# A hybrid decoder layer on eight cores: earlier x tiles in the prologue, and the later norms transposed by transfers with u set by VectorE

## The chip, the cores and the metric

The kernel runs on one Trainium2 chip with 8 cores. Each core works alone on two of the 16 batch rows. Every core has TensorE (PE, with its weight load PEld), VectorE (DVE), ScalarE (ACT), GpSimd (POOL) and SyncE (SP), which here only issues transfers. Each takes its instructions in order and waits on semaphores. The metric is the device time of the slowest core in microseconds, lower is better.

## The reference

For each batch row, x is 2048 tokens by 1024 channels, and the layer is

```
c_act = silu(c);  mod = c_act @ w_mod + b_mod           # nine vectors of 1024 per batch row
u = rms_norm(h, g_ffn1) * (1 + sc1) + sh1
h = h + 0.5 * (1 + gt1) * ((silu(u @ w1) * (u @ w3)) @ w2)          # FFN 1, hidden width 2816
u = rms_norm(h, g_mix) * (1 + sc2) + sh2
h = h + (1 + gt2) * token_mixing(u)   # dilated attention and gated linear attention, gated merge
u = rms_norm(h, g_ffn2) * (1 + sc3) + sh3
h = h + 0.5 * (1 + gt3) * (swiglu FFN 2 of u)
```

All of it is in 32 bit; the kernel multiplies in bf16 and adds up in 32 bit.

## The kernel before

h, the residual of one batch row, stays in on-chip memory as 16 tiles of 128 tokens by 1024 channels. u is the normed and modulated input of the matmuls, held transposed: channels on the partitions, 2048 tokens along. It is made in four quarters of 512 tokens, and a quarter comes from four tiles of h. A layer number l is 0 for FFN 1, 1 for the mixing and 2 for FFN 2; b is the batch row on the core (0 or 1).

**Norm.** For each tile, ScalarE squares the tile and sums it (`nsq`). For four tiles together ScalarE takes a logarithm and an exponential (`nrr`), which belong to another function table than silu. VectorE scales the tile into a bf16 buffer (`nmul`, tile `xs`, one of four buffers of tmp). Then the tile is transposed. For l = 0 TensorE does it: `turn` issues eight transposes of 128x128 into PSUM. For l = 1 and 2 SP issues one transposing transfer from the buffer straight into u (`tr`). Last, `uset` applies scale and shift for two channel groups at a time, i = 0 to 3; i = 0 and 2 are done by ScalarE, i = 1 and 3 by VectorE, from PSUM for l = 0, in place in u otherwise. A quarter has four `uset` jobs of two instructions.

**FFN.** The hidden width is cut in 22 slices of 128, in rounds of 6, 4, 6 and 6. For a slice f and a quarter ts, `a` is 8 matmuls of u with w1, `b` is 8 with w3; ScalarE takes silu of `a`, VectorE multiplies it with `b` out of PSUM (`g`). At the end of a round `o` multiplies by w2 and VectorE adds it to h. In the first round the order is quarters 0 and 1 with the first pair of slices, then with the second pair, then quarter 2, then 3.

**Weights.** One load brings 1 MB into one of two staging buffers, and GpSimd casts it. The load for a buffer waits for the cast that last read it. A pair of slices needs two loads, w1 and w3.

**Prologue.** x0 to x3 are loaded first (512 KB each), then eight matrices of w_mod (1 MB each) that give shift and scale of the first norm. Their casts to bf16 are shared by VectorE and ScalarE, and small matmuls (`mod`) and additions (`modset`) follow. Then come the first weights and the rest of x.

**Order.** The order on every engine is fixed before the run by a planner: jobs have assumed durations, what they wait for, and buffers they take and free. It starts, time by time, the job that can start first; between jobs that can start at the same time the class decides (`cls`, 0 ahead of 1), then the time at which they became ready. TensorE's dense matmuls are a stream with a look ahead of 10 jobs; `turn` is outside the stream. Where the planner's durations differ from the chip's, an engine waits in its fixed order.

**The end of FFN 2 of batch row 0.** When a tile of h is final, SP stores it to y, loads x of batch row 1 into the same place, and the first norm of batch row 1 follows, between the matmuls of the last round.

Of the kernel before, what the change touches and what calls it, by code (L numbers as in the profile page):

```python
# [17 lines left out]
TS = 512  # L18
# [274 lines left out]
def lay_out():  # L293
# [44 lines left out]
    def norm(l, b, tt, after):  # L338
        g = tt // 4
        J("ACT", ("nsq", l, b, tt), 1.06, after, takes=[("xs", ("xs", l, b, tt))], cls=1)  # L340
        if tt % 4 == 3:
            J("ACT", ("nrr", l, b, g), 0.5, [("nsq", l, b, t) for t in range(tt - 3, tt + 1)], cls=1)
            for t in range(tt - 3, tt + 1):
                J("DVE", ("nmul", l, b, t), 0.85, [("nrr", l, b, g)], cls=1)
                if l:
                    J("SP", ("tr", l, b, t), 1.3, [("nmul", l, b, t)], frees=[("xs", l, b, t)])
                else:
                    J("PE", ("turn", l, b, t), 0.46, [("nmul", l, b, t), ("turn", l, b, t - 1) if t % 4 else None],
                      takes=[("hi", ("turn", l, b, g, i)) for i in range(4)] if t % 4 == 0 else [], frees=[("xs", l, b, t)])
            for i in range(4):  # L350
                if l:
                    J("DVE" if i % 2 else "ACT", ("uset", l, b, g, i), 0.65 if i % 2 else 1.42, [("tr", l, b, t) for t in range(tt - 3, tt + 1)] +
                      [("modA", l), ("modset", 12 * l + i)], cls=1)
                else:
                    J("DVE" if i % 2 else "ACT", ("uset", l, b, g, i), 0.9 if i % 2 else 1.35, [("turn", l, b, tt), ("modA", l), ("modset", i)],
                      frees=[("turn", l, b, g, i)], cls=1)
# [21 lines left out]
    def ffn(l, b):  # L378
# [5 lines left out]
        def pair(f):  # L384
            for k in ("w1", "w3"):
                ask((k, l, b, f), ring="wffn")
# [30 lines left out]
        for r, (f0, nf) in enumerate(ROUNDS):  # L417
            pairs = range(f0, f0 + nf, 2)
            if r == 0:
                pair(0)  # L420
                if first:
                    for tt in range(4, 8):
                        J("SP", ("x", 0, tt), 1.85, [("load", ("w1", 0, 0, 0))])
                pair(2)
                if first:
                    for tt in range(8, 16):
                        J("SP", ("x", 0, tt), 1.85, [("load", ("w3", 0, 0, 2))])
                    for tt in range(16):
                        norm(0, 0, tt, [("x", 0, tt)])
                for ts in ((0, 1), (2,), (3,)):  # L430
                    for p in (0, 2):
                        for t in ts:
                            ab(p, t)
                            ab(p + 1, t)
                pair(4)
                if first:
                    for t in range(8, 12):
                        ask(("wmod", t), ring="wffn")
                        mod(t)
                    rows(0, 0)  # L440
                w2(0)
                for ts in range(4):
                    ab(4, ts)
                    ab(5, ts)
            elif r < LAST:
                for k, f in enumerate(pairs):
                    pair(f)
                    if k == 0:
                        w2(r)
                    for ts in range(4):  # L450
                        ab(f, ts)
                        ab(f + 1, ts)
                    if first:
                        for _ in range(2):
                            t = back.pop(0)
                            ask(("wmod", t), ring="wffn")
                            mod(t)
            else:
                for f in pairs:
                    pair(f)  # L460
                w2(r)
                for ts in range(4):
                    for f in range(f0, f0 + nf):
                        ab(f, ts)
                    for tt in range(4 * ts, 4 * ts + 4):
                        o(r, tt)
                    if first:
                        for t in back[4 * ts:4 * ts + 4]:
                            ask(("wmod", t), ring="wffn")
                            mod(t)  # L470
            if r < LAST:
                for tt in range(16):
                    o(r, tt)
# [219 lines left out]
def emit(nc, pl, first):  # L693
# [29 lines left out]
    with es:  # L723
# [46 lines left out]
            c2=lambda b, s, i: ev["T"](b, s, "bank", i), c3=lambda *k: ev["onm"](*k), on=lambda *k: ev["onl"](*k),  # L770
            gr=lambda *k: ev["sg"](*k), ga=lambda *k: ev["tha"](*k), gg=lambda *k: ev["thb"](*k),
            wba=lambda *k: ev["ma"](*k), wbg=lambda *k: ev["mb2"](*k), wo=lambda *k: ev["hadd"]("wo", *k),
            xs=lambda l, b, tt: turned(l, b, tt) if l else ev["ps"]("turn", l, b, tt), bt=lambda *k: ev["ex"](*k),
            r32=lambda *k: ev["qkn"](*k),
            af=lambda *k: ev["afin"](*k, 1), et=lambda *k: ev["qd"](*k), bk=lambda *k: ev["kd"](*k),
            rs=lambda *k: ev["onm"](*k, 1), th=lambda w, *k: ev["ma" if w == "a" else "mb2"](*k),
# [5 lines left out]
        def turned(l, b, tt):  # L782
            return landed["t%d" % (pl.place[("xs", l, b, tt)][1] - 4)](l, b, tt)
# [134 lines left out]
        def _(eng):  # L918
# [4 lines left out]

            def uready(l, b, ts, parts=range(4)):
                for i in parts:
                    q.wait_ge(*(ev["uact"] if i % 2 == 0 else ev["udve"])(l, b, ts, i))

            def dense(job, wv, cols, ts, l, b):
                gone(q, *job)
# [247 lines left out]
        def _(eng):  # L1177
            q = Waiter(eng)

            def act(out, in_, func, bias=0.0, scale=1.0, accum_out=None):  # L1180
                return eng.activation(out=out, in_=in_, func=func, bias=bias, scale=scale, accum_out=accum_out)  # L1181
# [18 lines left out]
            for job in pl.order["ACT"]:  # L1200
# [30 lines left out]
                    act(rr[:, i, :], rr[:, i, :], AF.Exp, scale=-0.5).then_inc(ev["nrr"].add(*k), 1)  # L1231
                elif kind == "uset":
                    l, b, g, i = k
                    if l:
                        for tt in range(4 * g, 4 * g + 4):
                            q.wait_ge(*turned(l, b, tt))
                    else:
                        q.wait_ge(*ev["ps"]("turn", l, b, 4 * g + 3))
                    q.wait_ge(*ev["modA"](l))
                    q.wait_ge(*ev["mod"](12 * l + i))  # L1240
                    for dc in (2 * i, 2 * i + 1):
                        uv = u[:, dc, g * TS:(g + 1) * TS]
                        r = act(uv, uv if l else bank16("turn", l, b, g, i)[:, (dc % 2) * TS:(dc % 2 + 1) * TS],
                                AF.Identity, modT[:, l * 24 + dc, b:b + 1], Amod[:, l, dc, b:b + 1])
                    r.then_inc(ev["uact"].add(*k), 1)
                elif kind == "silu":
# [112 lines left out]
        def _(eng):  # L1359
# [35 lines left out]
            for job in pl.order["DVE"]:  # L1395
# [35 lines left out]
                        ev["nmul"].add(*k), 1)  # L1431
                elif kind == "uset":
                    l, b, g, i = k
                    if l:
                        for tt in range(4 * g, 4 * g + 4):
                            q.wait_ge(*turned(l, b, tt))
                    else:
                        q.wait_ge(*ev["ps"]("turn", l, b, 4 * g + 3))
                    q.wait_ge(*ev["modA"](l))
                    q.wait_ge(*ev["mod"](12 * l + i))  # L1440
                    for dc in (2 * i, 2 * i + 1):
                        uv = u[:, dc, g * TS:(g + 1) * TS]
                        r = ts_(uv, uv if l else bank16("turn", l, b, g, i)[:, (dc % 2) * TS:(dc % 2 + 1) * TS],
                                Amod[:, l, dc, b:b + 1], modT[:, l * 24 + dc, b:b + 1], ALU.mult, ALU.add)
                    r.then_inc(ev["udve"].add(*k), 1)
                elif kind == "g":
# [368 lines left out]
```

## Time and profile before

| | us |
|---|---|
| median of 3 runs | 3224.44 |
| fastest, slowest run | 3222.53, 3247.54 |
| profiled execution | 3221.47 |
| span of the profiled core (the slowest, core 7) | 3219.9 |
| spans of the eight cores | 3211.8 to 3219.9 |
| mean granted TensorE clock of the cores | 0.992 to 0.995 |

The span is from the first to the last instruction of a core. Times in the rows below are from the start of the span of core 7.

### The profile page before, as it was taken

What the parts mean: (1) busy time and instruction counts of PE and PEld (TensorE: products, weight loads), DVE (VectorE), ACT (ScalarE), POOL (GpSimd) and SP (SyncE); (2) the same over time, 40 slices, a digit from 0 to 9 for tenths busy, and PEclk for the clock granted to TensorE, in tenths of its full rate; (3) what the DMA queues carried; (4) which work ended last, traced back from release to release, by engine and by line L of the source; (5) the groups of instructions that cost most, each with busy time, mean ns of one, the idle gap of its engine ahead of it and who ended that gap; (6) DMA issues with size and microseconds to landing.
All of it is one profiled execution on the core that took longest, in us unless ns stands there. A gap on an engine that the chain in (4) does not pass through costs nothing.

```text
span 3219.9 us, 51264 instructions; the slowest of 8 cores (3211.8 to 3219.9 us)
## 1 busy us (share of the span) xinstructions
PE 3120.8 (97%) x17924; PEld 1555.9 (48%) x17924; DVE 1474.5 (46%) x2238; ACT 1084.5 (34%) x1822; POOL 862.6 (27%) x798
## 2 busy tenths in 40 slices
PE   3999999999999999999999999999999999999999
PEld 2444444666644444444444444455566444444444
DVE  2334344677644442343343323458776444334233
ACT  4311035677641431110331110468765232301100
POOL 1433241113424352231130241010144244411310
PEclk8999999999999999999999999999999999999999
DMA  9543464221124662241560251231211355602511
GB/s 274 168 130 108 144 201 101 60 74 54 54 72 152 169 194 88 79 131 40 190 209 1 79 170 34 33 82 45 81 54 57 115 155 176 193 19 74 157 40 79
DMA packets 360543, 348.94 MB, mean 108 GB/s; under 512 B 76050, under 2 KB 332600, under 8 KB 360296
## 3 DMA queue, kind: packets, MB, share of 16 engines
q1 hardware_dynamic: 359584, 345.17, 35.6%
q8 instruction: 153, 2.51, 0.3%
q14 instruction: 94, 0.77, 0.1%
q10 hardware_dynamic: 712, 0.49, 0.1%
HBM read 312.05 MB, written 16.80 MB: 102 GB/s over the span
## 4 chain that ended last, share of the span: by engine, by line
PE 90%; ACT 3%; issue 2%; DMA 2%; DVE 2%; SPq 1%; POOL 1%; ACTq 0%; DVEq 0%; POOLq 0%
PE ps L922 89%; ACT tmp L1181 1%; DMA u<-tmp 1%; SPq L1744 1%; PE ps L987 1%; ACT L1181 1%; ACT half L1181 0%; DMA stg<-ffn_w 0%; DVE tmp L1367 0%; ACT u L1181 0%; DVE arena L1371 0%; DVE arena L1363 0%; POOL arena L1673 0%; DMA h<-x 0%; DMA tmp<-gla_gate_up 0%
## 5 line engine op out<-in xcount | busy, mean ns | idle before, releaser
L922 PE MATMUL ps<-u,wb 128*128 128x512 bf16 (+1 forms) x4480 | 1026.9, 380 | 11.3 <-DVE tmp L1371 4.4
L922 PE MATMUL ps<-u,arena 128*128 128x512 bf16 x4032 | 895.6, 380 | 11.7 <-ACT half L1181 4.9
L1181 ACT ACTIVATE half<-ps 128x512 bf16<-128x512 f32 x512 | 301.1, 595 | 1431.0 <-PE ps L922 1420.7
L922 PE MATMUL ps<-arena 128*128 128x512 bf16 (+4 forms) x3688 | 708.8, 347 | 6.9 <-DVE arena L1371 6.3
L922 PEld LDWEIGHTS ps<-u,wb 128*128 128x128 bf16 (+1 forms) x4480 | 428.1, 98 | 520.0 <-issue 28.3
L1363 DVE TENSOR_TENSOR arena<-ps,half 128x512 bf16<-128x512 f32 x352 | 243.3, 691 | 878.0 <-PE ps L922 862.0
L922 PEld LDWEIGHTS ps<-u,arena 128*128 128x128 bf16 x4032 | 393.4, 98 | 488.7 <-issue 22.9
L1363 DVE TENSOR_TENSOR h<-ps,h 128x512 f32<-128x512 f32 x576 | 398.1, 691 | 318.2 <-PE ps L922 317.9
L1685 POOL CAST wb<-stg 128x1024 bf16<-128x1024 f32 (+1 forms) x286 | 292.2, 1048 | 881.1 <-PE ps L922 742.7
L922 PEld LDWEIGHTS ps<-arena 128*128 128x128 bf16 (+1 forms) x3688 | 330.9, 100 | 369.1 <-issue 26.2
L1673 POOL TENSOR_TENSOR arena<-stg,gsh 128x512 bf16<-128x512 f32 x176 | 219.8, 1285 | 815.8 <-PE ps L922 783.0
L1685 POOL CAST arena<-stg 128x1024 bf16<-128x1024 f32 x144 | 147.4, 1052 | 307.2 <-DMA stg<-ffn_w 193.8
L922 PE MATMUL ps<-wb,u 128*128 128x128 bf16 (+1 forms) x2560 | 219.2, 243 | 2.5 <-DVE arena L1363 1.8
L1181 ACT ACTIVATE tmp<-ps 128x512 f32<-128x512 f32 x192 | 113.9, 597 | 306.2 <-PE ps L922 299.9
L922 PEld LDWEIGHTS ps<-wb,u 128*128 128x128 bf16 x2560 | 190.5, 111 | 32.4 <-issue 11.5
L1701 POOL TENSOR_SCALAR arena<-arena,tiny 128x256 bf16<-128x256 f32 x120 | 116.3, 980 | 189.5 <-DVE arena L1371 94.6
L1181 ACT ACTIVATE tmp<-h 128x1024 bf16<-128x1024 f32 x96 | 101.1, 1054 | 186.9 <-DVE h L1363 122.8
L922 PE MATMUL ps<-arena,wb 128*128 128x512 bf16 x640 | 158.7, 379 | 2.0 <-ACT tmp L1181 1.9
L1181 ACT ACTIVATE tmp<-tmp 128x512 f32<-128x512 f32 x176 | 111.0, 631 | 16.7 <-ACT tmp L1181 0.7
L1371 DVE SCALAR_TENSOR_TENSOR tmp<-cst,ps 128x512 f32<-128x512 f32 (+1 forms) x160 | 97.9, 649 | 31.5 <-PE ps L922 31.3
L922 PE MATMUL ps<-wb,arena 128*128 128x512 bf16 x512 | 111.8, 379 | 0.0
L1371 DVE SCALAR_TENSOR_TENSOR arena<-ps,smallT,tmp 128x512 bf16<-128x512 f32 x96 | 83.1, 874 | 44.5 <-ACT tmp L1181 44.1
(85 smaller groups left out, 1723.8 us busy)
## 6 DMA issues: line engine op xcount, KB each, us to landing
stg<-ffn_w SPq DMA_DIRECT2D x132, 1024.0 KB, 6.0
stg<-w_in SPq DMA_DIRECT2D x48, 1024.0 KB, 5.3
stg<-w_mod SPq DMA_DIRECT2D x28, 1024.0 KB, 6.6
stg<-w_in SPq DMA_DIRECT2D x52, 512.0 KB, 3.9
h<-x SPq DMA_DIRECT2D x32, 512.0 KB, 7.5
stg<-w_branch_gla SPq DMA_DIRECT2D x16, 1024.0 KB, 7.7
stg<-w_out SPq DMA_DIRECT2D x16, 1024.0 KB, 5.3
y<-h SPq DMA_DIRECT2D x32, 512.0 KB, 2.8
```

The source lines that it names most:

```text
L922: return eng.matmul(out=out, lhsT=lhsT, rhs=rhs, start=start, stop=stop)
L987: r = eng.transpose(out=bank16("turn", l, b, g, dc // 2)[:, o0:o0 + P], in_=src[:, dc * P:(dc + 1) * P], identity=ident_bf[:])
L1181: return eng.activation(out=out, in_=in_, func=func, bias=bias, scale=scale, accum_out=accum_out)
L1363: return eng.tensor_tensor(out=out, in0=in0, in1=in1, op=op)
L1371: return eng.scalar_tensor_tensor(out=out, in0=in0, scalar=s, in1=in1, op0=op0, op1=op1)
L1673: r = eng.tensor_tensor(out=w2buf[:, 2 * i + a, cs], in0=st[:, a * D + hf * TS:a * D + hf * TS + TS], in1=row_buf(l, b)[:, cs], op=ALU.mult)
L1685: r = eng.tensor_copy(out=slot(w)[:, o:min(o + D, size)], in_=st[:, o:min(o + D, size)])
L1701: eng.tensor_scalar(out=Sbf[:, cc % 8, :], in0=T_[cc % 2], scalar1=ebl[:, s % 3, c4:c4 + 1], scalar2=None, op0=ALU.mult).then_inc(ev["S"]. ...
L1744: eng.dma_start_transpose(out=u[:, :, tt * P:(tt + 1) * P], in_=t32("xs", l, b, tt)[:].bitcast(BF16)).then_inc(landed["t%d" % (pl.place[(" ...
```

## The change

- `x` tiles of the second quarter (x4 to x7) wait for the last w_mod load and not for the first w1 load; with the higher class they go ahead of w1 and w3 of the first pair. x8 to x11 wait for the first w3 and go ahead of the second pair. x12 to x15 stay behind the w3 of the second pair.
- For l = 0 of batch row 1, too, the tiles are transposed by transfers (`tr`) and no longer by TensorE. Only the first norm of batch row 0 keeps `turn`.
- Wherever a transfer transposes, all four `uset` jobs go to VectorE.

```
-                if l:
+                if l or b:
                     J("SP", ("tr", l, b, t), 1.3, [("nmul", l, b, t)], frees=[("xs", l, b, t)])
...
-                if l:
-                    J("DVE" if i % 2 else "ACT", ("uset", l, b, g, i), 0.65 if i % 2 else 1.42, [("tr", l, b, t) for t in range(tt - 3, tt + 1)] +
+                if l or b:
+                    J("DVE", ("uset", l, b, g, i), 0.65, [("tr", l, b, t) for t in range(tt - 3, tt + 1)] +
...
             if r == 0:
+                if first:
+                    for tt in range(4, 8):
+                        J("SP", ("x", 0, tt), 1.85, [("wm", 3)])
                 pair(0)
                 if first:
-                    for tt in range(4, 8):
-                        J("SP", ("x", 0, tt), 1.85, [("load", ("w1", 0, 0, 0))])
+                    for tt in range(8, 12):
+                        J("SP", ("x", 0, tt), 1.85, [("load", ("w3", 0, 0, 0))])
                 pair(2)
                 if first:
-                    for tt in range(8, 16):
+                    for tt in range(12, 16):
                         J("SP", ("x", 0, tt), 1.85, [("load", ("w3", 0, 0, 2))])
...
-            xs=lambda l, b, tt: turned(l, b, tt) if l else ev["ps"]("turn", l, b, tt), bt=lambda *k: ev["ex"](*k),
+            xs=lambda l, b, tt: turned(l, b, tt) if l or b else ev["ps"]("turn", l, b, tt), bt=lambda *k: ev["ex"](*k),
...
-                    q.wait_ge(*(ev["uact"] if i % 2 == 0 else ev["udve"])(l, b, ts, i))
+                    q.wait_ge(*(ev["uact"] if i % 2 == 0 and not (l or b) else ev["udve"])(l, b, ts, i))
...
-                        r = ts_(uv, uv if l else bank16("turn", l, b, g, i)[:, (dc % 2) * TS:(dc % 2 + 1) * TS],
+                        r = ts_(uv, uv if l or b else bank16("turn", l, b, g, i)[:, (dc % 2) * TS:(dc % 2 + 1) * TS],
```

## Rows read from the trace of the kernel before

**Rows 1.** The page: busy time, share and count of each engine.

```profile
PE 3120.8 (97%) x17924; PEld 1555.9 (48%) x17924; DVE 1474.5 (46%) x2238; ACT 1084.5 (34%) x1822; POOL 862.6 (27%) x798
```

**Rows 2.** Stretches: length, busy time per engine, clock, DMA share, GB/s.

```profile
0.00:50.00 50.00, 8.33 (x161) 7.63 (x162) 13.72 (x48) 18.55 (x23) 2.21 (x6) 0.87 0.93 275
...
50.00:100.00 50.00, 43.19 (x245) 21.97 (x246) 19.62 (x31) 32.88 (x53) 15.46 (x14) 0.89 0.82 256
```

**Rows 3.** Timeline of SP's queue: start and duration of issues.

```profile
32.77 3.14 SPq L1717 DMA_DIRECT2D stg<-ffn_w  x1
...
35.95 5.92 SPq L1740 DMA_DIRECT2D h<-x  x4
```

**Rows 4.** Timeline of GpSimd, first casts; in brackets idle time before.

```profile
46.97 2.02 POOL L1685 CAST arena<-stg 128x1024 bf16<-128x1024 f32 x2 [46.29 <-DMA stg<-ffn_w]
...
56.56 2.02 POOL L1685 CAST arena<-stg 128x1024 bf16<-128x1024 f32 x2 [7.58 <-DMA stg<-ffn_w]
...
59.42 2.02 POOL L1685 CAST arena<-stg 128x1024 bf16<-128x1024 f32 x2 [0.84 <-DMA stg<-ffn_w]
```

**Rows 5.** Timeline of TensorE in the first 85 us.

```profile
50.01 5.72 PE L922 MATMUL ps<-u,arena 128*128 128x512 bf16 x16 [0.58 <-DVE modT L1363]
...
62.14 2.72 PE L987 MATMUL ps<-ident_bf,tmp 128*128 128x128 bf16 x24 [6.41 <-DVE tmp L1367]
...
74.19 10.52 PE L922 MATMUL ps<-u,arena 128*128 128x512 bf16 x48 [0.39 <-ACT half L1181]
```

**Rows 6.** Timeline of ScalarE, table loads behind the start.

```profile
53.66 1.28 ACT L1181 ACT_TABLE_LOAD   x1 [4.01 <-PE ps L922]
...
59.23 1.28 ACT L1181 ACT_TABLE_LOAD   x1
```

**Rows 7.** Stretches, the two at a low clock in the prologue.

```profile
50.00:54.30 4.30, 4.29 (x11) 1.51 (x12) 0.86 (x2) 0.64 (x1) 0.00 (x0) 0.50 1.02 326
...
61.10:68.00 6.90, 5.86 (x32) 3.72 (x33) 2.76 (x4) 0.01 (x1) 0.45 (x2) 0.51 0.90 235
```

**Rows 8.** A group of 1570 to 1690 us, then TensorE's timeline there.

```profile
L987 PE MATMUL ps<-ident_bf,tmp 128*128 128x128 bf16 x128 | 8.6, 219 | 0.5 <-DVE tmp L1367 0.4
...
1575.88 1.06 PE L987 MATMUL ps<-ident_bf,tmp 128*128 128x128 bf16 x16
...
1576.77 1.89 PE L922 MATMUL ps<-u,arena 128*128 128x512 bf16 x8
```

**Rows 9.** The transposing transfers: issue ns min/median/max, then their landing.

```profile
L1744 SPq DMA_TRANSPOSE u<-tmp x64: 1215/1260/3500, 445.7 to 2776.6; - x64
...
DMA to landing us min/median/max: 3.0/3.2/7.1
```

**Rows 10.** Groups that set u, 440 to 3219 us: busy, mean, idle before.

```profile
L1368 DVE TENSOR_SCALAR u<-u,Amod,modT 128x512 bf16<-128x512 bf16 x64 | 22.6, 408 | 19.0 <-DMA u<-tmp 19.0
...
L1368 DVE TENSOR_SCALAR u<-ps,Amod,modT 128x512 bf16<-128x512 bf16 x16 | 7.6, 537 | 5.7 <-PE ps L987 5.7
...
L1181 ACT ACTIVATE u<-u,modT,Amod 128x512 bf16<-128x512 bf16 x64 | 47.0, 802 | 12.1 <-DMA u<-tmp 12.1
```

**Rows 11.** Timelines of VectorE and TensorE near 491 us.

```profile
491.38 0.73 DVE L1368 TENSOR_SCALAR u<-u,Amod,modT 128x512 bf16<-128x512 bf16 x2 [5.92 <-DMA u<-tmp]
...
492.86 1.89 PE L922 MATMUL ps<-u,arena 128*128 128x512 bf16 x8 [3.02 <-DVE arena L1363]
```

**Rows 12.** Timeline of ScalarE, start of attention, batch row 0.

```profile
564.43 1.50 ACT L1181 ACTIVATE u<-u,modT,Amod 128x512 bf16<-128x512 bf16 x2
```

**Rows 13.** Stretches at the starts of attention of both batch rows.

```profile
559.00:562.80 3.80, 1.87 (x8) 0.48 (x5) 1.26 (x2) 3.62 (x7) 0.00 (x0) 1.00 0.00 0
...
562.80:569.70 6.90, 5.49 (x13) 1.79 (x14) 2.25 (x2) 3.64 (x6) 1.04 (x1) 0.51 0.00 0
...
2130.00:2136.50 6.50, 2.35 (x9) 0.61 (x8) 3.40 (x3) 6.09 (x11) 0.00 (x0) 0.99 0.00 0
...
2136.50:2140.00 3.50, 3.49 (x9) 1.27 (x10) 0.00 (x0) 0.60 (x1) 1.04 (x1) 0.52 0.02 7
```

More of the change, by code:

```diff
@@ L1233, in _ @@
                     l, b, g, i = k
[L1234 to L1238, printed above, removed]
+                    q.wait_ge(*ev["ps"]("turn", l, b, 4 * g + 3))
                     q.wait_ge(*ev["modA"](l))
@@ L1241, in _ @@
                     for dc in (2 * i, 2 * i + 1):
-                        uv = u[:, dc, g * TS:(g + 1) * TS]
-                        r = act(uv, uv if l else bank16("turn", l, b, g, i)[:, (dc % 2) * TS:(dc % 2 + 1) * TS],
+                        r = act(u[:, dc, g * TS:(g + 1) * TS], bank16("turn", l, b, g, i)[:, (dc % 2) * TS:(dc % 2 + 1) * TS],
                                 AF.Identity, modT[:, l * 24 + dc, b:b + 1], Amod[:, l, dc, b:b + 1])
@@ L1433, in _ @@
                     l, b, g, i = k
-                    if l:
+                    if l or b:
                         for tt in range(4 * g, 4 * g + 4):
```

## The prediction

> **What bounds the kernel now.** I read the busy shares first. TensorE is busy 97% of the span [rows 1], so a change counts only if it removes TensorE work, TensorE idle time or time at TensorE's lower clock. The table of stretches then says where the missing 3% lie: TensorE works 8.3 of the first 50 us and 43.2 of the next 50 [rows 2], which is 48.5 of the 99 idle us of the whole span. So I read the first 75 us instruction by instruction.
>
> The load queue is the first thing to see. The first weight pair's w1 is issued at 32.8 and the four x tiles of the second quarter only behind it, at 36.0 [rows 3]. GpSimd can start the cast of w1 at 46.97 and that of w3 at 56.56 [rows 4]; between the two landed 2 MB of x and 1 MB of w3, so the queue brings 1 MB in 3.2 us. By that rate the last x of the second quarter is there at 46.97 + 6.4 = 53.4.
>
> TensorE starts its dense work at 50.0, stops after 16 matmuls, stands still 6.4 us until the second quarter's turns begin at 62.1, and has another small wait of 0.4 us at 74.2 [rows 5]. The stop is one of order. ScalarE loads the table for silu behind a 4.0 us wait for that same first matmul group, and only afterwards squares the remaining tiles and loads the table for the norm at 59.2 [rows 6]; 2.9 us later the turns start. Meanwhile w3's cast was over at 56.56 + 2.02 = 58.6 [rows 4], and the matmuls that need it stood in TensorE's queue behind the turns. The granted clock adds to it: 0.50 over 4.3 us, and 0.51 over 6.9 us with 5.86 us busy, the second of them just behind the idle time [rows 7]. That is the lower level, 1.2 GHz, and half of the busy time there is lost: 2.15 and 2.9 us. Together this prologue loses 6.4 + 0.4 + 2.15 + 2.9 = 11.9 us after time 50.0.
>
> **Part 1, the order of the loads.** Eight matrices w_mod still go first, then x4 to x7, w1, w3, x8 to x11, w1 and w3 of the second pair, x12 to x15. The queue carries the same bytes up to w3, so w3 keeps its 56.56. One MB ahead of the old place of w1 is 43.8; the four x are there 6.4 us later, at 50.2, and w1 at 53.4. The first dense work therefore comes 6.4 us later than its weights allow today, which is the price. Against it: ScalarE meets the x tiles ahead of the first silu, so the norm of the second quarter runs at once. The last square ends near 51.4 (with the planner's 1.06 us for it), then the same 2.9 us from table load to turn: turns from 54.3. The cast of w1 ends at 53.4 + 2.0 = 55.4, the first dense matmul follows between the turns, w3's cast ends at 58.6 as today, and the 16 matmuls that go before it cover until then at either clock. From 50.0 on I count 4.3 us idle (50.0 to 54.3), 2.15 us for the same 4.3 us of low clock after the start, and none later: 6.5 us. The gain is 11.9 - 6.5 = 5.4; I take **5.0**, since nothing says that TensorE's order has no gap at all.
>
> Is there a new hunger behind? The second pair's w1 is ready for its cast at 59.42 today [rows 4]. It now comes behind four x tiles: 56.56 + 6.4 + 3.2 = 66.2, cast over at 68.2, and its w3 at 71.4. Two quarters with the first pair hold 64 matmuls; at 48 in 10.5 us [rows 5] that is 14.0 us, with eight turned tiles (0.45 us each, below) 3.6 us, and 2.15 us of low clock, so TensorE has work from 54.3 until about 74. Cover is 6 us for w1 and, with 32 further matmuls that need w1 alone, over 9 us for w3. If the cover were gone, each MB would cost 3.2 us. Bounds for the part: 8 gained (no low clock after the start either) to 1 lost.
>
> **Part 2, the first norm of the second batch by transfers.** Leaving TensorE are 128 transposes of 128x128 [rows 8]. A busy mean of 219 ns overlaps its neighbours: the row of 16 begins at 1575.88 and the next matmul at 1576.77, so 16 take 0.89 us and 128 take **7.1 us**. All lie in a stretch where TensorE has no slack, so they come off the end one for one. In their place SP issues 16 transposing transfers, median 1.26 us each, landing after 3.2 us, at worst 7.1 [rows 9]. That is 20 us on SP's queue in four blocks of 5 us, each ahead of stores of y, loads of the next x and weight loads; the turned tile is a read of tmp and a write of u, with nothing new from HBM. The set of u by VectorE then reads SBUF, 408 ns instead of 537 from PSUM [rows 10].
>
> One rule of the Trainium skill speaks against this part. In "VectorE: DVE Perf Modes", section "Rules for kernel authors", a 128x128 transpose belongs on TensorE if PSUM will do as its place, and the section "The three transpose paths" puts it at 390 ns there and 1309 ns by transfer. With 390 ns the removal would be an estimated 50 us by that page and 128 transfers of 1309 ns 168 us; the trace shows 56 ns on TensorE in a row of 16, and eight blocks per transfer of 3.2 us, so my sum goes by the rows.
>
> What is late next? VectorE waits for the landing in its own queue, and behind it stand the multiplications that free PSUM banks. The nearest row is the second quarter's norm at 491: VectorE waited 5.9 us for the transfer, TensorE 3.0 us for VectorE [rows 11]. The new place has stores of y, loads of x and weight loads on the same queue, so it can happen there in any quarter. Per quarter the cost lies between 0 and 3.0 us; I take **+1.5** for all four, since the VectorE sets of all 16 quarters that are transferred today waited 19.0 us in sum for transfers [rows 10], 5.9 of them in this one.
>
> **Part 3, all sets of u from SBUF by VectorE.** ScalarE loses 64 of 802 ns, VectorE gains 64 of 408 ns [rows 10]. At the 16 quarters of the two later norms (four in each, both batch rows) the VectorE block grows from 1.6 to 3.2 us. At 491 this lengthens TensorE's wait by up to 1.6 us; elsewhere it mostly fits between multiplications. I take **+1.5** in all, bounds 0 and 16 x 1.6 = 26.
>
> It gives more back at the start of attention. There ScalarE is the late one: it sets part of u as late as 564.4 [rows 12] while squares and norms of q and k stand behind each other. TensorE is idle 1.9 + 1.4 us in the two stretches of the first batch and 4.15 us before 2136.5 in the second, and then runs at 0.51 over 6.9 us and 0.52 over 3.5 us, with 5.49 and 3.49 us busy [rows 13]: 2.7 and 1.7 us lost. Removing 4 x 0.8 us from ScalarE, half of it ahead of the last release of a bank, takes back about 1.6 us in the first batch and 3.4 in the second, whose last wait is for u itself: **5.0 us**. The low clock behind it may vanish or not: 0 to 4.4 more, and I take 0. Bounds: 0 to 9.4 gained.
>
> **The sum.** 5.0 + 7.1 + 5.0 - 1.5 - 1.5 = 14.1 us. The profiled execution took 3221.5 us with a span of 3219.9, and the median of the runs is 3224.4, their fastest 3222.5. 3221.5 - 14.1 = 3207.4; the profiled execution is 1 to 3 us under the others, so I write 3208.5.
>
> **The rivals.** (A) The prologue gives nothing: w1 comes late, TensorE's low clock lasts longer after the longer rest or its static order leaves a gap. For it: the first matmul moves by 5 us and a plan by assumed durations orders the queues. Against it: the 6.4 us wait falls away by construction of ScalarE's order. Then 3221.5 - 9.1 = 3212.4. (B) Slower: VectorE's in-order queue waits for late transfers. It costs 3.0 us in each of four new quarters and 1.6 us in each of the other 16, 38 us, against 17.1 gained: about 3242. Its place is the last round of each FFN. It decides once VectorE's block outlasts the banks ahead, as at 491. Against it: VectorE is busy only 46% of the span [rows 1], and its waits for transfers in the 16 quarters are 19.0 us in sum. The skill's preference for TensorE, named above, would show here and nowhere else. (C) The low clocks vanish as well, in attention and partly in the prologue: 3221.5 - 14.1 - 7 = 3200. (D) It does not do what it says: priorities in the planner keep the x tiles behind, or other orders shift in later stages. All jobs are ordered anew from the changed durations, and the third and fourth parts of the span can move by a few us either way; 3215 to 3225. The x tiles outrank the loads and share their condition, so the first half is unlikely.
>
> **How the numbers follow.** Chances: forecast 0.50, A 0.17, B 0.08, C 0.13, D 0.12. The range goes from C's lower side, 3197, to D's upper, 3224, leaving about 0.1 on each side at most; within it all known bounds fit but VectorE's worst. A change of 1%, 32 us, is about what a measurement of this kernel can tell from none. All gains at their upper bounds are 8 + 7.1 + 9.4 = 24.5 us and stay inside it: faster by over 1% 0.02, within 1% 0.95, slower 0.03.
>
> **What would show it.** Right: the cast of w1 near 53.4 and turns near 54 in the profile after, no TensorE wait over 1 us between 56 and 80; no transposes on TensorE after 110 us, so 128 fewer in all; 80 transposing transfers instead of 64; at the starts of attention a last set of u some 5 us earlier on VectorE and less than 2 us idle. Wrong: waits of TensorE for VectorE over 2 us near 1575 to 1680, a wait for the second pair's weights near 68, or a loss at stages that this change doesn't name.

## The result, and the profile after

| | before | after |
|---|---|---|
| median of the runs, us | 3223.6 (6 runs) | 3199.2 (6 runs) |
| ratio after / before, 95% interval | | 0.990 (0.9863 to 0.9936) |
| profiled execution, us | 3221.5 | 3196.5 |
| span of the slowest core, us | 3219.9 (core 7) | 3194.9 (core 1) |
| spans of the eight cores, us | 3211.8 to 3219.9 | 3185.7 to 3194.9 |

The medians lie 24 us apart, 0.76%; the ratio of the compared runs is 0.990, lower than the medians say because one run of the kernel before took 3247.5 us, and 0.9927 (0.9909 to 0.9945) in a second comparison later. The forecast was 14 to 15 us. Direction and range held; the size was too small by ten. Where one half of the chip ran at a lower clock, the ratios leave out the whole execution and the differences of spans below leave out that half, while the medians in this table have all six runs.

The page after, busy time by engine (against [rows 1]):

```profile
PE 3106.9 (97%) x17796; PEld 1548.4 (48%) x17796; DVE 1498.9 (47%) x2318; ACT 1025.7 (32%) x1740; POOL 863.6 (27%) x798
```

TensorE has 128 instructions less (17924 to 17796), ScalarE 59 us of work less, VectorE 24 more. TensorE's busy time fell by 13.9 us, which is more than the 7.1 of the removed transposes: busy time at a low clock is in it too.

The prologue of the changed kernel, SP's queue and TensorE (start, duration, engine, line, operation, count, idle before and who ended it), core 1 (against [rows 3], [rows 5]):

```profile
31.18 5.21 SPq L1738 DMA_DIRECT2D h<-x  x4
36.44 7.90 SPq L1715 DMA_DIRECT2D stg<-ffn_w  x2
44.38 6.93 SPq L1738 DMA_DIRECT2D h<-x  x4
54.94 4.12 SPq L1715 DMA_DIRECT2D stg<-ffn_w  x2
...
54.11 1.01 PE L990 MATMUL ps<-ident_bf,tmp 128*128 128x128 bf16 x8 [5.89 <-DVE tmp L1365]
55.55 2.72 PE L990 MATMUL ps<-ident_bf,tmp 128*128 128x128 bf16 x24 [0.43 <-DVE tmp L1365]
58.06 4.73 PE L925 MATMUL ps<-u,arena 128*128 128x512 bf16 x16
63.18 10.52 PE L925 MATMUL ps<-u,arena 128*128 128x512 bf16 x48 [0.39 <-ACT half L1184]
```

GpSimd's first casts and VectorE's scaling of the four x tiles (against [rows 4]):

```profile
52.38 2.48 POOL L1683 CAST arena<-stg 128x1024 bf16<-128x1024 f32 x2 [51.70 <-DMA stg<-ffn_w]
56.08 2.53 POOL L1683 CAST arena<-stg 128x1024 bf16<-128x1024 f32 x2 [1.22 <-DMA stg<-ffn_w]
66.55 2.02 POOL L1683 CAST arena<-stg 128x1024 bf16<-128x1024 f32 x2 [7.94 <-DMA stg<-ffn_w]
...
52.35 4.38 DVE L1365 TENSOR_SCALAR tmp<-h,tiny 128x1024 bf16<-128x1024 f32 x4 [2.70 <-ACT tiny L1184]
```

The order is the one that was meant, and three times are as forecast: turns from 54.1 (54.3), w3 cast until 58.6 (58.6), the second pair's w1 at 66.6 (66.2). w1 came at 52.4 (53.4). Now the stretches (start:end, length, busy time and count of PE, PEld, DVE, ACT, POOL, then granted clock, DMA share, GB/s), against [rows 7] and [rows 13]:

```profile
50.00:54.00 4.00, 0.00 (x0) 0.00 (x0) 1.65 (x2) 2.06 (x6) 1.62 (x2) 0.50 1.05 334
54.00:60.00 6.00, 5.46 (x37) 4.08 (x38) 4.35 (x7) 1.45 (x2) 3.39 (x3) 0.50 0.99 338
60.00:67.00 7.00, 6.61 (x30) 2.80 (x29) 1.06 (x3) 5.84 (x10) 0.45 (x1) 0.98 0.99 278
...
545.00:560.00 15.00, 15.00 (x109) 8.67 (x107) 10.38 (x16) 13.72 (x23) 2.08 (x2) 1.00 0.42 91
560.00:570.00 10.00, 10.00 (x126) 7.79 (x125) 6.34 (x10) 4.16 (x7) 1.04 (x1) 1.00 0.30 83
...
2100.00:2117.00 17.00, 17.00 (x148) 10.96 (x147) 11.20 (x18) 13.78 (x23) 2.08 (x2) 1.00 0.37 90
```

This is where the reader sees most of the surprise. In [rows 13] the start of attention had TensorE half idle and then at 0.51; after, it is busy for 15.00 of 15.00 and 17.00 of 17.00 us at 1.00. The clock holds for all eight cores: between 545 and 575 their mean was 0.89 to 0.94 before and is 1.00 after, and the same between 2115 and 2145. The prologue still has a low clock, on this core for all 6 us behind the first turn, but hardly any from 60 on (0.98).

**Where the time went, place by place.** I take the start of the n-th matmul of TensorE (transposes of `turn` not counted, since their number changes) and ask how much earlier it comes than in the profiled execution of the kernel before; the median over the cores whose records are complete, in us. "e1" to "e6" are the experiments of the next section.

| matmul, its time before | after | e1 | e2 | e3 | e4 | e5 | e6 |
|---|---|---|---|---|---|---|---|
| 200, 78 | 3.2 | 2.0 | 0.2 | 0.7 | 0.1 | 0.2 | 0.2 |
| 1900, 407 | 4.2 | 2.7 | -0.1 | 0.7 | -0.6 | 0.9 | -0.1 |
| 2400, 495 | 6.8 | 5.6 | 1.8 | 2.6 | 1.4 | 3.7 | 2.1 |
| 2900, 574 | 12.2 | 4.4 | 1.0 | 8.0 | 6.8 | 6.6 | 6.1 |
| 8700, 1551 | 12.5 | 4.8 | 2.7 | 7.1 | 7.9 | 5.3 | 7.4 |
| 9400, 1711 | 20.0 | 5.0 | 7.6 | 7.0 | 8.3 | 5.5 | 6.9 |
| 11200, 2101 | 21.0 | 5.4 | 8.1 | 8.2 | 8.4 | 5.6 | 6.9 |
| 11400, 2142 | 28.6 | 5.8 | 8.2 | 15.9 | 16.0 | 10.7 | 13.2 |
| 15900, 2832 | 26.7 | 4.7 | 7.7 | 15.8 | 14.3 | 8.3 | 12.2 |
| last, 3214 | 26.5 | 4.5 | 7.7 | 15.8 | 14.3 | 8.3 | 12.2 |

Column "after" by differences: prologue and the rest of FFN 1 +4.2, around 491 +2.6, start of attention of the first batch row +5.4, the stretch of the replaced norm +7.5, a further 1.0 until 2101, start of attention of the second +7.6, and from 2142 on -2.1; with +0.3 between 574 and 1551 these make 26.5.

The 2.6 around 491 are mostly not the change's. Nothing that e2 alters comes before 1551, and it shows 1.9 there all the same. The profiled execution of before was unlucky there: two of its cores waited 3.0 us [rows 11] and 4.0 us and two more 1.4 us, so the median over its cores is late. Such waits do come back, on single cores: 3.9 us on core 3 of e5, 3.1 on core 2 of e6, 3.0 on core 3 of e4. In the traces with all sets of the mixing norm on VectorE (e3, after, e7 to e10) none is over 1.7 us; whether the sets are the reason was not tested apart. So this table flatters every kernel by about 2 us, and the total to hold against a forecast is the 24 of the timed runs.

### The profile page after: what moved, and what is told of

It reads as the page before. It is cut to its first block, busy times and chain, and to the rows that moved or that the text cites. A ratio compares the mean times of both kernels' runs of the same rounds, so it can differ in the third digit from the quotient of the medians.

```text
span 3194.9 us, 51046 instructions; the slowest of 8 cores (3185.7 to 3194.9 us)
## 1 busy us (share of the span) xinstructions
PE 3106.9 (97%) x17796; PEld 1548.4 (48%) x17796; DVE 1498.9 (47%) x2318; ACT 1025.7 (32%) x1740; POOL 863.6 (27%) x798
## 4 chain that ended last, share of the span: by engine, by line
PE 92%; ACT 2%; DVE 2%; issue 2%; DMA 1%; SPq 1%; ACTq 0%; POOL 0%; DVEq 0%; POOLq 0%
PE ps L925 91%; ACT tmp L1184 1%; SPq L1742 1%; ACT L1184 1%; DVE tmp L1365 1%; DMA u<-tmp 0%; ACT half L1184 0%; DVE arena L1361 0%; DVE arena L1369 0%; PE ps L990 0%; DVE tmp L1369 0%; ACTq L1187 0%; DMA h<-x 0%; PE ps L1098 0%; DMA tmp<-gla_gate_up 0%
## 5 line engine op out<-in xcount | busy, mean ns | idle before, releaser
L1184 ACT ACTIVATE half<-tmp 128x512 bf16<-128x512 f32 (+1 forms) x160 | 90.9, 595 | 31.7 <-DVE tmp L1369 31.2
```

## The experiments

The figures are the ratio to the kernel before on the same chip with its 95% interval, and the difference of the median span of cores, all comparable runs of a kernel taken together. The difference of spans is used for sums; it comes with no interval. Every edit also makes the planner order all jobs anew, so each experiment is its edit together with the order that follows from it.

### e1: the order of the loads alone

```
+                if first:
+                    for tt in range(4, 8):
+                        J("SP", ("x", 0, tt), 1.85, [("wm", 3)])
                 pair(0)
                 if first:
-                    for tt in range(4, 8):
-                        J("SP", ("x", 0, tt), 1.85, [("load", ("w1", 0, 0, 0))])
+                    for tt in range(8, 12):
+                        J("SP", ("x", 0, tt), 1.85, [("load", ("w3", 0, 0, 0))])
                 pair(2)
                 if first:
-                    for tt in range(8, 16):
+                    for tt in range(12, 16):
...
```

> Only the order of the loads is changed (x4 to x7 ahead of the first weights, x8 to x11 ahead of the second pair). Theory A, as the profile after reads: TensorE reaches its 200th matmul about 3 us earlier than before and keeps that, so the whole is about 3 us faster. Theory B, the term of the prediction: 5.0 us faster. Theory C, the order alone is worth nothing and the 3 us there come from other reordered jobs: under 1 us.

Measured: 0.9989 (0.9978 to 1.0), span -3.9 us. The order gives some 3 to 4 us: nearer the lower of the two values than to 5.0.

### e2: the norm of the second batch row by transfers alone, the sets still shared with ScalarE

```
-                if l:          # tr, uset, its waits and its operands
+                if l or b:
```

> Only the first norm of batch row 1 goes by transfers, with the sets of u still shared by ScalarE and VectorE. Theory A: 7.1 us less TensorE work between 1570 and 1690 us and no new wait, so 7 us faster. Theory B, the prediction: 7.1 less 1.5 us of new waits of TensorE, 5.6 us faster, and waits of 1 to 3 us for VectorE or ScalarE are seen in that stretch.

Measured: 0.9985 (0.9974 to 0.9996), span -4.9 us; between the matmuls 8700 and 9400 it gains 4.9. The transposes are gone from TensorE (7.1 us), and 2.2 come back as waits. Their rows on core 7, TensorE first, then ScalarE:

```profile
1605.08 1.89 PE L922 MATMUL ps<-u,arena 128*128 128x512 bf16 x8 [0.39 <-ACT half L1181]
1636.81 1.89 PE L922 MATMUL ps<-u,arena 128*128 128x512 bf16 x8 [0.48 <-ACT half L1181]
1640.81 9.22 PE L922 MATMUL ps<-arena 128*128 128x512 bf16 x42 [0.82 <-ACT half L1181]
1669.42 3.62 PE L922 MATMUL ps<-u,arena 128*128 128x512 bf16 x16 [0.39 <-ACT half L1181]
1674.51 31.24 PE L922 MATMUL ps<-u,arena 128*128 128x512 bf16 x144 [1.48 <-ACT half L1181]
...
1580.12 2.93 ACT L1181 ACTIVATE u<-u,modT,Amod 128x512 bf16<-128x512 bf16 x4 [4.08 <-DMA u<-tmp]
1610.76 2.93 ACT L1181 ACTIVATE u<-u,modT,Amod 128x512 bf16<-128x512 bf16 x4 [3.10 <-DMA u<-tmp]
1647.47 2.93 ACT L1181 ACTIVATE u<-u,modT,Amod 128x512 bf16<-128x512 bf16 x4 [6.80 <-DMA u<-tmp]
```

It is ScalarE, not VectorE, that stands in its queue for the transfers, 3 to 7 us at a time, and then holds `silu` back by a block of 2.9 us; TensorE waits for `half` each time. With the sets on VectorE, in the changed kernel, the same stretch shows only this on TensorE, core 1, and on the new transfers:

```profile
1591.36 1.89 PE L925 MATMUL ps<-u,arena 128*128 128x512 bf16 x8 [0.39 <-ACT half L1184]
1612.66 5.34 PE L925 MATMUL ps<-u,wb 128*128 128x512 bf16 x24 [0.43 <-ACT half L1184]
1658.11 31.24 PE L925 MATMUL ps<-u,arena 128*128 128x512 bf16 x144 [0.39 <-ACT half L1184]
...
L1742 SPq DMA_TRANSPOSE u<-tmp x16: 1215/1261/1939, 1558.7 to 1661.2; - x16
...
DMA to landing us min/median/max: 3.1/3.3/4.9
```

16 transfers of 1.26 us each, landing after 3.3 us (at worst 4.9), with no wait of TensorE for VectorE.

### e3: all sets of the later norms to VectorE, nothing else

```
+def on_dve(l, b, g, i):
+    return i % 2 == 1 or l > 0
...
-                    J("DVE" if i % 2 else "ACT", ("uset", l, b, g, i), 0.65 if i % 2 else 1.42, ...
+                    J("DVE" if on_dve(l, b, g, i) else "ACT", ("uset", l, b, g, i), 0.65 if on_dve(l, b, g, i) else 1.42, ...
```

> Only the sets of u of the two later norms go to VectorE alone. Theory A: the larger part of the gain is here, 12 to 16 us: about 7 us at each start of attention, where TensorE neither stands still nor falls to its lower clock, about 2 us near 490, less 2 to 3 us lost at the norm ahead of FFN 2 of batch row 1. Theory B, the prediction: 5.0 less 1.5, so 3.5 us faster, and the low clock at the starts of attention stays.

Measured: 0.9971 (0.9945 to 0.9998), span -13.0 us. Not 3.5: the move of the sets is the largest part of the change. By the table all of it comes at two places, +5.4 between matmuls 2400 and 2900 and +7.7 between 11200 and 11400. The three parts alone make 3.9 + 4.9 + 13.0 = 21.8 us; the whole change has a span difference of 23.3 in its first comparison and 24.8 in a later one. They add up but for 1.5 to 3 us, and the wait for ScalarE that e2 alone has, 2.2 us, is of that size; that it is the reason is argued, not shown.

### e4: the sets of one quarter per batch row only

```
+def on_dve(l, b, g, i):
+    return i % 2 == 1 or (l == 1 and g == 3)
```

> VectorE alone sets u in just the last quarter of the mixing norm, once for each batch row: 4 of ScalarE's 32 sets of the later norms leave it. Theory A: both starts of attention gain their 7 us each, 13 to 14 us in all, so this is nearly all that the sets give. Theory B, the gain of the sets is spread over all norms, or comes from orders that shift later on: 4 us or less here.

Measured: 0.9958 (0.9942 to 0.9974), span -14.4 us. Four jobs of ScalarE in the whole kernel, eight instructions of 0.8 us, make the gain of e3. The other 28 jobs of e3 give nothing that shows. TensorE and VectorE at the place, core 0 (before: [rows 12], [rows 13]):

```profile
559.21 1.89 PE L927 MATMUL ps<-u,wb 128*128 128x512 bf16 x8
560.93 0.38 PE L927 MATMUL ps<-half,bd_bf 128*128 128x512 bf16 x1
561.15 6.35 PE L927 MATMUL ps<-wb,u 128*128 128x128 bf16 x96
...
554.14 1.37 DVE L1373 TENSOR_SCALAR u<-u,Amod,modT 128x512 bf16<-128x512 bf16 x4
556.10 1.38 DVE L1373 TENSOR_SCALAR u<-u,Amod,modT 128x512 bf16<-128x512 bf16 x4
```

u is complete at 557.5 (556.10 + 1.38) and not at 565.9 (564.43 + 1.50), and there is no bracket of idle time on TensorE. In the kernel before these brackets stood there, core 7, first and second batch row:

```profile
562.07 0.38 PE L922 MATMUL ps<-half,bd_bf 128*128 128x512 bf16 x1 [1.41 <-ACT half L1181]
564.05 1.87 PE L922 MATMUL ps<-u,wb 128*128 128x512 bf16 x4 [1.61 <-ACT tmp L1181]
566.08 4.53 PE L922 MATMUL ps<-u,wb 128*128 128x512 bf16 x12 [0.16 <-ACT u L1181]
...
2132.50 0.38 PE L922 MATMUL ps<-half,bd_bf 128*128 128x512 bf16 x1 [1.40 <-ACT half L1181]
2136.51 4.38 PE L922 MATMUL ps<-u,wb 128*128 128x512 bf16 x12 [2.30 <-ACT u L1181]
```

Only 0.16 and 2.30 us of that idle time end with u itself. The rest ends with ScalarE's squares (`half`) and norms (`tmp`) of q and k. Three things changed at once here: u comes earlier, ScalarE has less to do, and the low clock is gone. The next two experiments pull the first two apart.

### e5: ScalarE keeps its sets, but does them early

```
-                      [("modA", l), ("modset", 12 * l + i)], cls=1)
+                      [("modA", l), ("modset", 12 * l + i)], cls=-1 if l == 1 and g == 3 else 1)
```

> The kernel before, but ScalarE's two sets of u in the last quarter of the mixing norm get the highest priority, so both come ahead of the square and the norms of q that stood before them. ScalarE does the same work as before, only u is complete some 6 us earlier. Theory B, what starts attention late is the late u alone: both starts gain their 7 us, 13 to 14 us in all, as when VectorE does the sets. Theory A, what starts it late is ScalarE's load of 3.2 us among squares and norms, whose banks TensorE waits for: only a part comes, 3 to 8 us, and TensorE still stands still for 1 to 3 us at each start and falls to its lower clock.

The edited line lays out VectorE's two sets of that quarter too, so they also come early.

Measured: 0.9983 (0.9971 to 0.9995), span -5.4 us. u is complete even earlier than in e4, at 555.8 (552.89 + 2.93), but at ScalarE's cost. TensorE and ScalarE, core 0:

```profile
556.64 1.89 PE L922 MATMUL ps<-u,wb 128*128 128x512 bf16 x8 [0.50 <-ACT tmp L1181]
...
562.63 0.38 PE L922 MATMUL ps<-half,bd_bf 128*128 128x512 bf16 x1 [1.55 <-DVE arena L1371]
562.85 4.14 PE L922 MATMUL ps<-wb,u 128*128 128x128 bf16 x64
...
552.35 0.60 ACT L1181 ACTIVATE half<-ps 128x512 bf16<-128x512 f32 x1
552.89 2.93 ACT L1181 ACTIVATE u<-u,modT,Amod 128x512 bf16<-128x512 bf16 x4
555.72 0.67 ACT L1181 ACTIVATE tmp<-ps,tiny 128x512 f32<-128x512 f32 x1
```

The squares and norms of q and k, which empty the PSUM banks, stand behind a block of 2.9 us, and TensorE still waits. The clock is at 1.00 on all eight cores here too; the idle pieces are 0.5 and 1.6 us at the first start, against 1.4 and 1.6 on core 7 before, and some 2 us remain at each start. In place this gains 2.9 and 5.1 us by the table, against 5.4 and 7.6 in e4, and 2.4 of it are lost again behind 2142, against 1.7 in e4. So early u and a full clock alone are worth 8 of the 13 us in place and 5 of the 14 at the end.

### e6: the sets as in e4, and ScalarE's old load put back at the old places

```
+                    if k[1:] in ((0, "k", 2), (1, "q", 2)):
...
+                        for dc in range(2):
+                            act(half[2 * k[1] + dc][:], rmask[:], AF.Identity, modT[:, 24 + dc, k[0]:k[0] + 1], ...)
```

The four activations per batch row have the size and duration of the old sets; their results are used by nothing.

> VectorE alone sets u in the last quarter of the mixing norm, but ScalarE is given four activations of the same size at the places where its two sets stood (their results are not used). Theory A, ScalarE's load: the gain of 13 to 14 us shrinks to 0 to 6, TensorE stands still again and the low clock is back. Theory B, the late u: the gain stays at 12 us or more.

Measured: 0.9991 with a wide interval (0.992 to 1.0062), as one of four compared runs took 3248.6 us, so by the ratio nothing is settled; span -11.4 us. TensorE and the added activations, core 6:

```profile
559.40 0.38 PE L927 MATMUL ps<-half,bd_bf 128*128 128x512 bf16 x1 [0.17 <-ACT half L1186]
560.08 1.89 PE L927 MATMUL ps<-u,wb 128*128 128x512 bf16 x8 [0.30 <-ACT tmp L1186]
...
557.27 1.50 ACT L1186 ACTIVATE half<-rmask,modT,Amod 128x512 bf16<-128x512 bf16 x2
564.03 1.51 ACT L1186 ACTIVATE half<-rmask,modT,Amod 128x512 bf16<-128x512 bf16 x2
```

With the load back in ScalarE's queue in two pieces of 1.5 us, TensorE waits 0.47 us where it had stood for 3.3 before. It costs about 3 of the 14 us by the spans, 2.1 by the last matmul of the table. So the greater part of ScalarE's load was harmless once u came early, though most of the idle time before had ended with ScalarE's squares and norms. The order of TensorE's matmuls suggests why: before, no matmul that reads u lies between the squares' matmuls at 560.29 and 562.07, while here eight of them fill that place (560.08). Together with e5: the load is cheap in two pieces and dear as one block ahead of the squares; u late is dear, since TensorE then has nothing in its order to do between the squares, and the idle time is followed by the low clock. The whole gain needs both, u early and no block on ScalarE. An early u and the order laid out for it were not tested apart.

### e7: the changed kernel with FFN 2's sets shared again

```
+def on_dve(l, b, g, i):
+    return i % 2 == 1 or l == 1 or (l == 0 and b == 1)
```

> The changed kernel, but for FFN 2 the sets of u stay shared by ScalarE and VectorE. Theory A: the 1 to 2 us that the changed kernel loses between the 14400th and the 15900th matmul (norm ahead of FFN 2 of batch row 1) come from VectorE's longer block there and come back: 1 to 2 us faster than the changed kernel, 24 to 26 faster than before. Theory B, that loss comes from elsewhere: as the changed kernel or slower.

Measured: one comparable run, 3198.5 us, so no ratio; span 25.7 us below before. The loss between matmuls 15000 and 15900, 1.6 us in the changed kernel (28.3 to 26.7), is not there (26.7 and 26.7), but 1.6 less had been gained before. From this alone no difference from the changed kernel can be told. Against theory A stands e3 as well: it has the longer blocks of VectorE at every one of these norms and loses nothing there.

### e8: the changed kernel with unused matmuls while TensorE waits for the x tiles

```
+                        if (l, b, g) == (0, 0, 1):
+                            uready(0, 0, 0)
+                            for _ in range(12):
+                                mm(bank("turn", l, b, g, 0), ident_bf[:], u[:, 0, 0:TS], True, True)
```

The results of the twelve matmuls are used by nothing.

> The changed kernel, and TensorE does 12 matmuls of 512 columns whose result is overwritten while it waits for the second quarter's tiles at 50 us. Theory A: the clock rises before the turns and the first dense matmuls, which the changed kernel runs at the lower clock until 60 us; 3 us of that come back, so the 200th matmul is 2 to 3 us earlier than in the changed kernel and the whole about 26 us faster than before. Theory B: the clock rises no earlier, or the extra matmuls delay the turns: 0 to 2 us slower than the changed kernel.

Measured: two comparable runs, median 3198.5 us and no ratio; span -25.8 us. The aim, a full clock behind the wait, is reached. Stretches of core 5 of this kernel:

```profile
50.00:54.00 4.00, 4.00 (x10) 1.47 (x11) 1.45 (x2) 2.26 (x6) 0.82 (x1) 1.00 1.04 324
54.00:57.00 3.00, 2.44 (x27) 1.61 (x26) 2.87 (x3) 0.00 (x0) 1.66 (x2) 1.00 0.97 333
57.00:60.00 3.00, 2.98 (x20) 1.64 (x21) 1.90 (x4) 2.02 (x3) 2.02 (x2) 1.00 0.98 317
```

and its dense row of 48 matmuls starts at 61.47 (63.18 on core 1 after):

```profile
54.78 1.06 PE L994 MATMUL ps<-ident_bf,tmp 128*128 128x128 bf16 x16
56.36 1.27 PE L994 MATMUL ps<-ident_bf,tmp 128*128 128x128 bf16 x16 [0.52 <-DVE tmp L1369]
57.46 3.62 PE L925 MATMUL ps<-u,arena 128*128 128x512 bf16 x16
61.47 10.52 PE L925 MATMUL ps<-u,arena 128*128 128x512 bf16 x48 [0.39 <-ACT half L1188]
```

But one core says little: over the cores with a complete row of 48 it starts at 60.4 to 63.2 here (median 61.0) and at 60.7 to 64.2 in the changed kernel (median 62.4), and there two of the latest, 64.1 and 64.2, are cores whose clock was full all the time. What spreads the cores is when their loads land. The medians put the cost of the low clock in the prologue at 1.4 us, inside that spread; the changed kernel's own repeat (e10) has a median of 63.0.

### e9 and e10: both small edits together, and the changed kernel again beside it

e9 is the changed kernel with the edits of e7 and e8; e10 is the changed kernel, unaltered.

> The changed kernel, with both of the small edits that seemed to gain apart: the sets of u for FFN 2 shared with ScalarE as in the kernel before, and twelve idle matmuls of 512 columns on TensorE (identity with u, into the turn's bank, result unused) while it waits for the x tiles of the second quarter. Theory A (the two small losses of the changed kernel are real and separate: the norm ahead of FFN 2 costs about 2 us and the low clock behind the first turns 1.5 to 2 us): median core span 3 to 4 us under that of the changed kernel on the same chip, near 3188 us. Theory B (what is given back there is taken up later by slack on other engines): within 1 us of the changed kernel.

> The changed kernel itself once more, on the same chip and in the same session as the one with the two small edits, so that small differences can be read. All theories expect a ratio to the kernel before of 0.990 to 0.993 and a median core span 23 to 26 us below it.

Measured on one chip: e9 0.9913 (0.99 to 0.9927), runs of 3194.1 to 3197.4 us, median 3196.4; e10 0.9927 (0.9909 to 0.9945), 3198.4 to 3200.7 us, median 3200.2. Median spans 26.8 and 24.8 us below before. The four runs of the one lie below the three of the other, by 3.8 us in the median and 1.9 us in the median span: more than the 1 us of the second theory, less than the 3 to 4 of the first, and inside both intervals. It is the fastest version measured, by about 0.1%.

## Why the prediction was right in its direction and wrong in its size

**What bounds the kernel.** TensorE does, as said, and its missing shares were read at the right places: the prologue, the transposes and the starts of attention. Of the places that the prediction does not name, the stretch from 1711 to 2101 moved by 1.0 us, and behind 2142 the changed kernel gives back 2.1, of which more below.

**Part 1, forecast 5.0, measured about 4.** 3.9 us alone by the spans and 2.7 at the 1900th matmul (e1); 3.2 at the 200th matmul and 4.2 at the 1900th in the changed kernel. The turns came at 54.1, and the second pair's w1 was never missed. The missing 1 us lies, on core 1, in two small terms: the low clock lasted until 60, so 5.46 us of busy time at 0.50 lost 2.7 and not 2.15; and two waits of 0.4 us (55.55 and 63.18) stayed where I counted no idle. On three of the eight cores (5, 6 and 7) the clock was never low at this place; on core 7 of before it was low in both stretches [rows 7]. I priced one core's clock as if it were the kernel's. The second low stretch, valued at 2.9, did vanish: before it is there on all eight cores between 60 and 64 us, after no core has a low clock from 64 us on.

**Part 2, forecast 7.1 less 1.5, measured 7.5 in place** (7.2 in the trace of e10). The 7.1 are right: 16 transposes in 0.89 us, 128 fewer, all off the end. The 1.5 for VectorE waiting for transfers did not come. In the changed kernel TensorE waited at most 0.43 us in the stretch on core 1, for ScalarE. VectorE's waits for transfers sum to 16.1 us in 160 sets, against 19.0 in 64 sets before [rows 10]:

```profile
L1366 DVE TENSOR_SCALAR u<-u,Amod,modT 128x512 bf16<-128x512 bf16 x160 | 58.1, 426 | 16.1 <-DMA u<-tmp 16.1
```

The nearest row that I priced by, 491 [rows 11], is a wait that single cores have and others not: in the same execution it was 4.0 us on core 1 and absent on cores 0, 3 and 5, and I priced four quarters by one core. The wait that I had in mind does exist, on ScalarE: e2 has it, 2.2 us, as long as ScalarE takes part in the sets. The Trainium skill, "VectorE: DVE Perf Modes", section "The three transpose paths", puts a block at 390 ns on TensorE and 1309 ns by transfer, and its section "Rules for kernel authors" would have kept this transpose on TensorE. The measurement decides otherwise here: 56 ns per block in a row of 16 on TensorE, but on the engine that bounds the kernel; 16 transfers, each landing after 3.3 us, on a queue with room; 5 to 7.5 us gained.

**Part 3, the step that failed.** "It gives more back at the start of attention ... takes back about 1.6 us in the first batch and 3.4 in the second ...: 5.0 us. The low clock behind it may vanish or not: 0 to 4.4 more, and I take 0." Measured: 5.4 and 7.6, together 13.0 in the changed kernel, 13.1 in e3 alone. The place and the engine were the right ones, ScalarE late at the set of u; the term was mis-sized twice. First, idle time. I had read 1.9 + 1.4 and 4.15 us of it, 7.5 in all, and took back as much as ScalarE lost work, 0.8 us at a time. But the idle time is not measured by ScalarE's work: in e6 that work is back and only 0.47 us of waits with it at the first start. With the sets on VectorE u is complete 8 us earlier, the matmuls that read it fill TensorE's order between the squares, and all 7.5 went. Second, the clock. In these stretches it stood at 0.51 behind that idle time, on every core, and with the idle time gone it did not fall: another 4.4 by my own rows. 7.5 + 4.4 = 11.9, within about 1 us of the 13.0 measured. Place by place it fits less well, 6.0 against 5.4 and 5.9 against 7.6. Core 7, from which the rows come, is not the common case: from 545 to 575 us its mean clock was 0.89, with two other cores, and 0.94 on five; from 2115 to 2145 it was 0.94, with one other, and 0.89 on six. Both numbers were in [rows 13]; I chose the ends of the range that gave back least. My upper bound, 9.4, was itself too low, since it added the full 4.4 to the 5.0.

**The +1.5 for VectorE's longer blocks** is not borne out. The changed kernel gives back 2.1 us from 2142 on, 1.6 of them ahead of FFN 2 of the second batch row, and with those sets shared (e7) that loss is absent. But e3, which has the longer blocks at all sixteen quarters, gives back 0.1 from 2142 on, while e1 and e4, whose sets of FFN 2 are shared as before, give back 1.3 and 1.7. By these traces the blocks cost nothing that shows; where the 2.1 comes from stays open.

**The rivals.** A (the prologue gives nothing) fell with e1, B (VectorE's queue waits) with e2 and the trace after, D with the traces: the orders are as meant. C (the low clocks vanish as well, about 3200) is what happened in attention; in the prologue the one after the start stayed on five of the eight cores. The runs gave 3199, and that C's number is so near is in part luck: it has part 3's idle time at 5.0 and not 7.5, and part 1 and the two costs too high. It had 0.13, though the rows spoke for its half in attention, had I asked what the low clock comes after. All gains at their upper bounds made 24.5 us in the prediction; the measured 24 lies at that end by different terms.

## What to carry to other kernels

When an engine in order waits for an operand that a saturated engine makes, price the wait by when the operand would be complete on a free engine, and not by the work taken off the saturated one: here eight instructions of 0.8 us were worth 13 us. Where rows show a lower TensorE clock right behind idle time on every core, as at both starts of attention here, price the two together and say so; not every idle time is followed by it, as the last section shows. And look for the few jobs at the critical place first, as two quarters of the sixteen did all of it.

## What the runs showed of the hardware

- The clock behind the start differs from core to core in the same execution. In the profiled execution after, cores 5, 6 and 7 stood at 1.00 from 44 to 76 us, while cores 0 to 4 stood at 0.50 from 44 us until some time between 54 and 61. At the starts of attention all eight cores fell in the traces of the kernel before, of e1 and of e2, and none in e5, whose idle pieces there are at most 1.6 us. A fall does not follow every idle time: near 491 us of the kernel before, the clock fell behind TensorE's wait of 4.0 us on core 1 (0.50 from 493 to 496) and not behind that of 3.0 us on core 7 (1.00 from 493 to 500).
- VectorE's scaling of four x tiles took 4.38 us while GpSimd cast beside it at 52.4, and the casts 2.48 and 2.53 instead of 2.02. In the kernel before, at 61.2, with a cast beside them for the first 0.2 us only, the four took 2.76 us. That the two engines slow each other is argued from these overlaps only; no run took the cast away.
